# Transformer layer on eight cores: conditioning slices loaded at time zero, x in quarters behind them, the first norm spread over the first FFN group

**Trace summary.** The page is one execution under the profiler, slowest core; times in us unless marked ns, Lnnn a source line. Parts: engine busy times, 40 slices in busy tenths (PEclk is TensorE's granted clock), DMA queues, the critical chain, the costliest instruction groups (busy, mean ns, idle before and its releaser), DMA issues.

```text
span 2026.7 us, 35755 instructions; the slowest of 8 cores (2014.7 to 2026.7 us)
## 1 busy us (share of the span) xinstructions
PE 1826.9 (90%) x12580; PEld 962.0 (47%) x12580; DVE 1141.2 (56%) x2066; ACT 725.5 (36%) x1194; POOL 333.6 (16%) x418
## 2 busy tenths in 40 slices
PE   3379999999977999999999999875996999999998
PEld 0134444444436766766676554432442444444443
DVE  0365666666674555555555522882545766666666
ACT  4321111111174555665666658631317211111110
POOL 0000000000005444354445310440000000000000
PEclk9989999999978999999999999987998999999999
DMA  9730443334462102103103234059851111122105
GB/s 232 123 67 0 75 82 53 53 53 74 89 180 65 48 34 64 54 28 69 49 30 62 59 77 82 10 111 203 182 120 32 31 33 32 32 43 51 32 1 167
DMA packets 47230, 145.80 MB, mean 72 GB/s; under 512 B 5032, under 2 KB 6224, under 8 KB 40016
## 3 DMA queue, kind: packets, MB, share of 16 engines
q0 software_dynamic: 8928, 74.45, 21.5%
q1 hardware_dynamic: 38128, 69.05, 12.0%
HBM read 184.37 MB, written 33.56 MB: 108 GB/s over the span
## 4 chain that ended last, share of the span: by engine, by line
PE 80%; DMA 8%; DVE 3%; ACT 3%; issue 3%; SPq 1%; POOL 1%; DVEq 0%; ACTq 0%; POOLq 0%
PE psum L526 68%; PE psum L1055 7%; PE psum L1004 4%; DMA arena<-zgate 3%; DMA arena<-wblob 2%; DMA xspill<-arena 1%; DMA arena<-xT 1%; SPq L180 1%; PE psum L920 1%; DVE arena L1282 1%; ACT arena L1017 1%; DVE arena L660 1%; POOL arena L1281 1%; ACT arena L667 1%; PE psum L1102 0%
## 5 line engine op out<-in xcount | busy, mean ns | idle before, releaser
L526 PE MATMUL psum<-arena 128*128 128x512 bf16 (+4 forms) x8868 | 1585.8, 336 | 170.6 <-DVE arena L1348 36.5
L526 PEld LDWEIGHTS psum<-arena 128*128 128x128 bf16 (+1 forms) x8868 | 774.9, 99 | 952.1 <-issue 264.2
L731 DVE SCALAR_TENSOR_TENSOR arena<-psum,arena 128x512 f32<-128x512 f32 x704 | 479.8, 743 | 2.3 <-PE psum L526 2.0
L707 ACT ACTIVATE arena<-psum 128x512 f32<-128x512 f32 x176 | 104.9, 597 | 774.4 <-PE psum L526 450.5
L1017 ACT ACTIVATE arena<-psum 128x1024 bf16<-128x1024 f32 (+1 forms) x288 | 273.3, 975 | 133.6 <-PE psum L1004 99.8
L710 DVE TENSOR_TENSOR arena<-arena,psum 128x512 bf16<-128x512 f32 x176 | 120.9, 688 | 336.2 <-PE psum L526 332.7
L180 POOL DMA_DIRECT2D arena<-wblob x62 | 33.9, 547 | 1165.7 <-PE psum L526 1158.1
L1055 PE MATMUL psum<-arena 128*128 128x129 bf16 x2176 | 169.9, 220 | 3.9 <-DVE arena L1074 2.3
L1055 PEld LDWEIGHTS psum<-arena 128*128 128x128 bf16 x2176 | 133.8, 97 | 39.5 <-issue 28.8
L1004 PE MATMUL psum<-arena 64*128 64x256 bf16 (+1 forms) x1152 | 105.6, 268 | 16.9 <-ACT arena L1087 8.2
L1030 DVE TENSOR_TENSOR arena<-arena 128x256 bf16<-128x256 bf16 (+1 forms) x184 | 74.9, 431 | 37.4 <-ACT arena L1017 28.8
(11 more groups left out here) (75 smaller groups left out, 740.2 us busy)
## 6 DMA issues: line engine op xcount, KB each, us to landing
arena<-wblob POOLq DMA_DIRECT2D x22, 1536.0 KB, 12.7
arena<-wblob POOLq DMA_DIRECT2D x32, 1024.0 KB, 11.2
zgate<-arena SPq DMA_DIRECT2D x64, 256.0 KB, 2.4
arena<-zgate SPq DMA_DIRECT2D x64, 256.0 KB, 10.7
arena<-xT SPq DMA_DIRECT2D x4, 2048.0 KB, 27.1
xspill<-arena SPq DMA_DIRECT2D x4, 2048.0 KB, 8.6
arena<-xspill SPq DMA_DIRECT2D x8, 1024.0 KB, 19.7
outT<-arena SPq DMA_DIRECT2D x32, 256.0 KB, 2.9
```

Source lines behind the costliest of these rows:

```text
L526: e.matmul(out_ap, l, r, start=s0, stop=s1),
L707: ta = B.op("act", lambda e, sap=sap, gb=gb: e.activation(sap[:], psum[:, gb, :], AF.Silu), deps=sdeps + [tg])
L731: tx = B.op("dve", lambda e, d=d, db=db, tsl=tsl: e.scalar_tensor_tensor(xT[:, d, tsl], psum[:, db, :], hg[:, d:d + 1], xT[:, d, tsl], ALU ...
```

**Timings so far.**

- median of 3 runs: 2024.8 us (2023.7 to 2217.22)
- the profiled execution: 2028.38 us, span of its slowest core 2026.7 us
- spans of the eight cores: 2014.7 to 2026.7 us
- PE busy: 1826.9 us, 90% of the span
- ACT, DVE, POOL busy: 725.5, 1141.2, 333.6 us
- chain that ended last: PE 80%, DMA 8%, DVE 3%, ACT 3%, issue 3%
- chain by line, outside PE: wblob loads 3%, xT load 1%

**Computes.**

```python
mod = (silu(c) @ w_ada + b_ada).reshape(b, 9, d)       # adaLN: 3 sub-layers x (shift, scale, gate)
sh0, sc0, g0, sh1, sc1, g1, sh2, sc2, g2 = [mod[:, j] for j in range(9)]
h = rmsnorm(x) * (1 + sc0) + sh0                       # macaron FFN 1
x = x + 0.5 * g0 * (silu(h @ w_gate1) * (h @ w_up1)) @ w_down1
h = rmsnorm(x) * (1 + sc1) + sh1                       # differential attention || chunked gMLP
x = x + g1 * (merged(h) @ w_o)
h = rmsnorm(x) * (1 + sc2) + sh2                       # macaron FFN 2
x = x + 0.5 * g2 * (silu(h @ w_gate2) * (h @ w_up2)) @ w_down2
```

**Patch.** Ada slices 0 to 5 leave the rotation of the three slots. They get places of their own in SBUF (0 to 3 in the room of hT, 4 and 5 in room that is used later) and are issued by GpSimd without any wait, with the first two FFN groups among them; the slots' plan begins with ffn1 0, ffn1 1, ada 6. Quarter 0 of x is issued at once, quarter 1 waits for ada 3 to have landed, quarters 2 and 3 each for the quarter ahead. Statistics and application of the norm of block T are emitted just ahead of the first gate and up products of unit (0, T); the application waits for the four ada slices that lay in hT to have been used. The 128 small loads of the bias table wait for the last quarter of x. The step from g=0 to g=1 is no longer deferred, the hidden tile gets four buffers, and the scheduler's DMA model goes from 230 to 310 bytes per ns.

```diff
--- before.py
+++ after.py
@@ -226,7 +226,7 @@
             if t.sem is None:
                 t.end = s + c + (200.0 if e == "pe" else 100.0)
             else:
-                link[0] = max(link[0], s + 1500.0) + t.nbytes / 230.0
+                link[0] = max(link[0], s + 1500.0) + t.nbytes / 310.0
                 t.end = link[0] + 1000.0
             out.append(t)
             for u in t.users:
@@ -313,14 +313,9 @@
     return np.ascontiguousarray(W[:, c0:c1].reshape(8, 128, n).transpose(1, 0, 2).reshape(128, 8 * n))
 
 def slice_plan():
-    order = []
-    for i in range(4):
-        order.append(("ada", i))
-    order.append(("ffn1", 0))
-    order.append(("ada", 4))
-    order.append(("ada", 5))
-    nxt = 6
-    for g in range(1, NFG):
+    order = [("ffn1", 0), ("ffn1", 1), ("ada", 6)]
+    nxt = 7
+    for g in range(2, NFG):
         order.append(("ffn1", g))
         if nxt < 18:
             order.append(("ada", nxt))
@@ -353,7 +348,7 @@
     w_ada = inp["w_ada"][0]
     w_in = inp["w_in"][0]
     parts = []
-    for kind, i in slice_plan():
+    for kind, i in slice_plan() + [("ada", i) for i in range(6)]:
         if kind == "ada":
             a = _pk(w_ada, 512 * i, 512 * i + 512)
         elif kind in ("ffn1", "ffn2"):
@@ -430,7 +425,7 @@
     cA_d = nc.dram_tensor("cA", [128, NA], F32, kind="ExternalInput").ap()
     cB_d = nc.dram_tensor("cB", [128, NB], F32, kind="ExternalInput").ap()
     cC_d = nc.dram_tensor("cC", [32, 264], F32, kind="ExternalInput").ap()
-    wb_d = nc.dram_tensor("wblob", [128, WTOT], F32, kind="ExternalInput").ap()
+    wb_d = nc.dram_tensor("wblob", [128, WTOT + 6 * 4096], F32, kind="ExternalInput").ap()
     out_d = nc.dram_tensor("outT", [D, S], F32, kind="ExternalOutput").ap()
     scr_h = nc.dram_tensor("ebscr", [8, 384], BF16, kind="Internal")
     xs_d = nc.dram_tensor("xspill", [NT, 128, 8 * TB], F32, kind="Internal").ap()
@@ -487,14 +482,18 @@
 
         wsem = [B.new_sem("wslot") for _ in range(NSLOT)]
         W = {"next": 0, "load": {}, "rel": {}}
+        s_a0 = [B.new_sem("ada0") for _ in range(6)]
+        ada_view, ada_load = {}, {}
+
+        def ada_early(i):
+            ada_view[i] = view(H_OFF + 8192 * i if i < 4 else P_OFF + 32768 + 8192 * (i - 4), BF16, 4096)
+            ada_load[i] = B.dma("pool", ada_view[i][:], wb_d[:, WTOT + 4096 * i:WTOT + 4096 * i + 4096], s_a0[i])
 
         def w_ensure(i):
             while W["next"] <= i and W["next"] < len(plan):
                 j = W["next"]
                 assert j < NSLOT or (j - NSLOT) in W["rel"], (j, plan[j])
                 deps = W["rel"].get(j - NSLOT, []) if j >= NSLOT else []
-                if j == 0:
-                    deps = list(deps) + [x_tok[0], x_tok[1], x_tok[2]]
                 n = slice_size(plan[j][0])
                 W["load"][j] = B.dma("pool", slots[j % NSLOT][:, 0:n], wb_d[:, offs[j]:offs[j] + n],
                                      wsem[j % NSLOT], deps)
@@ -533,7 +532,17 @@
         t_cC = B.dma("sp", cC[0:32, :], cC_d, s_c)
         t_cl = [t_cA, t_cv, t_cC]
         xsem = [B.new_sem("xload") for _ in range(NT)]
-        x_tok = [B.dma("sp", xT[:, :, T * TB:(T + 1) * TB], xT_v[:, :, T * TB:(T + 1) * TB], xsem[T]) for T in range(NT)]
+        x_tok = []
+        for T in range(NT):
+            if T == 1:
+                for i in range(4):
+                    ada_early(i)
+                w_ensure(0)
+                ada_early(4)
+                ada_early(5)
+                w_ensure(1)
+            xd_ = [] if T == 0 else ([ada_load[3]] if T == 1 else [x_tok[T - 1]])
+            x_tok.append(B.dma("sp", xT[:, :, T * TB:(T + 1) * TB], xT_v[:, :, T * TB:(T + 1) * TB], xsem[T], xd_))
 
         t_const = B.op("dve", lambda e: e.memset(ones_b[:], 1.0))
         t_ebz = B.op("dve", lambda e: e.memset(ebrow[0:8, :], 0.0))
@@ -556,15 +565,19 @@
         te = B.op("act", lambda e: e.activation(ebrow[0:8, 127:383], psum[0:8, 7, 0:256], AF.Exp), deps=[tb, t_ebz])
         bank_rd[7].append(te)
         s_eb = B.new_sem("eb")
-        tw = B.dma("sp", scr_h.ap(), ebrow[0:8, :], s_eb, deps=[te])
+        tw = B.dma("sp", scr_h.ap(), ebrow[0:8, :], s_eb, deps=[te, x_tok[3]])
         t_eb = [B.dma("sp", EB2[k:k + 1, :, :], bass.AP(scr_h, 127 - k, [[0, 1], [384, 8], [1, 256]]), s_eb, deps=[tw]) for k in range(128)]
 
         mod_tok = {}
         mod_sl = []
         ada_bank = [lambda: 7]
+        ada_rd = []
 
         def ada_slice(i):
-            slot, lt = w_get(("ada", i))
+            if i < 6:
+                slot, lt = ada_view[i], ada_load[i]
+            else:
+                slot, lt = w_get(("ada", i))
             w = slot[:, 0:4096].rearrange("p (k n) -> p k n", k=8)
             bank = ada_bank[0]()
             tok = None
@@ -572,7 +585,10 @@
                 tok = mm_group(psum[:, bank, sub:sub + 1],
                                [(w[:, kc, sub * 128:(sub + 1) * 128], sc_bf[:, kc:kc + 1]) for kc in range(8)],
                                [lt, t_sc], bank, sig=(sub == 3))
-            w_release(("ada", i), [tok])
+            if i >= 6:
+                w_release(("ada", i), [tok])
+            else:
+                ada_rd.append(tok)
             t = B.op("dve", lambda e, i=i, bank=bank: e.tensor_tensor(
                 modT[:, 4 * i:4 * i + 4], psum[:, bank, 0:4], cA[:, A_BADA + 4 * i:A_BADA + 4 * i + 4], ALU.add),
                 deps=[tok] + t_cl)
@@ -670,11 +686,11 @@
                 return th
             return block
 
-        def ffn_phase(name, h_tok, hg, ada_iter, final_out, epilogue=None, early=None, init=()):
+        def ffn_phase(name, h_tok, hg, ada_iter, final_out, epilogue=None, early=None, init=(), pre=None, nhid=2):
             gu_pe = [[] for _ in range(NT)]
             w_rd = [[] for _ in range(NFG)]
             sgb = Rot([palloc(F32, TB) for _ in range(2)], init)
-            hid = Rot([palloc(BF16, 2 * TB).rearrange("p (j t) -> p j t", j=2) for _ in range(2)], init)
+            hid = Rot([palloc(BF16, 2 * TB).rearrange("p (j t) -> p j t", j=2) for _ in range(nhid)], init)
             gbanks, ubanks, dbanks = Rot([0, 1]), Rot([2, 3]), (db1 if name == "ffn1" else Rot([4, 5, 6, 7]))
             x_last = {}
             out_toks = []
@@ -743,14 +759,15 @@
             for i, (g, T) in enumerate(units):
                 cur = nxt
                 more = i + 1 < len(units)
-                defer = early is not None and more and units[i + 1] == (1, 0)
-                if more and not defer:
+                if pre is not None and more and units[i + 1][0] == 0:
+                    pre(units[i + 1][1])
+                if more:
                     nxt = open_gu(*units[i + 1])
                     emit_gu(*units[i + 1], nxt, (0,))
                 if i == 0 and early is not None:
                     early()
                 last_pe = emit_down(g, T, cur, range(0, 4))
-                if more and not defer:
+                if more:
                     emit_gu(*units[i + 1], nxt, (1,))
                 last_pe = emit_down(g, T, cur, range(4, NCH))
                 if epilogue is not None and g == NFG - 1:
@@ -759,9 +776,6 @@
                     w_release((name, g), w_rd[g])
                     if ada_iter is not None:
                         ada_iter(g)
-                if defer:
-                    nxt = open_gu(*units[i + 1])
-                    emit_gu(*units[i + 1], nxt, (0, 1))
             return rots_out(sgb, hid), out_toks
 
         s_out = B.new_sem("out")
@@ -770,12 +784,17 @@
         preset()
         db1 = Rot([4, 5, 6, 7])
         ada_bank[0] = lambda: db1.next()[1]
-        nb0 = make_norm(modT[:, 0:8], der[:, 0:8], ada_bank[0], P_OFF, nrs=4)
-        st0 = [nb0(T, [x_tok[T], t_const], [], [], phase="stats") for T in range(NT)]
-        tk = None
-        for i in range(4):
-            tk = ada_slice(i)
-        mod_finish0(0, tk)
+        nb0 = make_norm(modT[:, 0:8], der[:, 0:8], ada_bank[0], P_OFF, nrs=2)
+        h_tok0 = [None] * NT
+
+        def norm0(T):
+            info = nb0(T, [x_tok[T], t_const], [], [], phase="stats")
+            if T == 0:
+                for i in range(4):
+                    ada_slice(i)
+                mod_finish0(0, None)
+            h_tok0[T] = nb0(T, [x_tok[T], t_const], mod_tok[0], ada_rd[0:4], phase="apply", info=info)
+
         ada_next = [6]
 
         def early0():
@@ -784,8 +803,6 @@
             mod_finish0(1, tk)
 
         def ada_iter(g):
-            if g == 0:
-                return
             if ada_next[0] < 18:
                 i = ada_next[0]
                 ada_next[0] += 1
@@ -799,8 +816,8 @@
                     ada_iter(-1)
 
         po[0] = P_OFF + 14336 + 4096
-        h_tok0 = [nb0(T, [x_tok[T], t_const], mod_tok[0], [], phase="apply", info=st0[T]) for T in range(NT)]
-        nb1 = make_norm(modT[:, 24:32], der[:, 16:24], ada_bank[0], U_OFF, nsq=8)
+        norm0(0)
```

(3 more changed lines are left out.)

**Outcome.** About level: a run takes 0.5% more time than it did.

The changed kernel takes 2034.93 us (median; 2024.43 for the kernel before, beside it), a ratio of 1.005 with a 95% interval of 1.0033 to 1.0068. It is 10 us slower, where 15 us less was forecast. Some executions of either kernel fall into a slower state, in which the cores of a die show a lower granted clock; ratios and intervals here are of the other executions alone.

The account below looks back on a forecast made before the run. The prediction took DMA and the norm to bound the opening, TensorE the rest. It weighed a 10 us gain (quarter 0 starved) against 30 (even share), took 15, and forecast 2010 us, range 1993 to 2023.

Parts of the forecast that it names:

- which way the DMA engines would share: Opening: beside eight weight loads, quarter 0 of x gets about a fourth of their bytes and lands near 58 us.
- the last quarter: Opening: behind 10.5 MB of weights (66 us) and 8.4 MB of x (26 us), x's last quarter lands near 98 us.
- what follows from the late quarter: FFN group 0: about 16 us of ScalarE and VectorE chain per block; blocks start near 75, 99, 115, 130, group 1 near 140.
- The wait for group 1's weights: TensorE ahead of FFN group 1: the 13.5 us wait goes outright, since these weights are issued at time zero.
- the gain of 30 us: Opening, if x gets an even share: first product near 46 us, group 1 near 120, a gain of 30 us.
- The way out that the prediction named: Opening: quarter 0 beyond 65 us, down products tied to next statistics, norms serial; group 1 at 160, 2035 us; slower by over 2% 0.02.
- What group 1 starts earlier is what the kernel gains: Behind the opening: TensorE bounds everything, so group 1's earlier start, 10 us in the starved case, is the kernel's gain.

**Why the prediction was wrong.**

x comes in four quarters, one for each block of 512 tokens; a group is the weights of 256 hidden channels of the first FFN, and each group runs the four blocks in turn. The main cause of the slowdown is the late landing of the first quarter of x. It shares the DMA engines with nine weight loads that wait for nothing and lands at 69 us instead of 26, so that block 1's norm meets block 0's norm and products on ScalarE and TensorE. With those loads held until that quarter had landed, and nothing else changed, the kernel took 2019.17 us instead of 2034.93, 0.41% faster than the kernel before instead of 0.5% slower.

1. **Right: which way the DMA engines would share.** The prediction said that the quarter would be starved beside the weights. The term was mis-sized: near 58 us was forecast, from eight weight loads beside it of which 7.9 MB would pass first, and it lands at 67 to 70, beside nine. Of the 11.6 MB of the first 66 us (181 GB/s from 2 us on), 2.1 MB are that quarter and 0.3 MB constants, so some 9.2 MB of weights passed: x got a little less than a fourth of what the weights got. The quarter was complete only as nearly the whole queue of weights (10.5 MB) was.
2. **Right: the last quarter.** It was forecast near 98 us and lands near 100. That the total of bytes fixes this moment held.
3. **Wrong: what follows from the late quarter.** This is the step that failed. The prediction let the blocks start their FFN products near 75, 99, 115 and 130 us and group 1 near 140, as if block 1's norm could begin when its quarter is there. Blocks 0, 1 and 2 started at 86.5, 119.6 and 144.0 us. Block 1's quarter lay in SBUF from 82.5 us on, but ScalarE was still at block 0's norm, and in the fixed order of the engines block 1's column sums stand behind most of block 0's down products: ScalarE waited 7.2 us for TensorE in the middle of the squares. In the run with the first quarter ahead, block 0's products were over but for the last four (73.5 us) when block 1's quarter landed (86.8), and block 1 started at 105.1: 18 us after the landing instead of 37. The prediction also left the clock out: TensorE was at 1.2 GHz for 20 to 34 us of the opening, by core, instead of 10 to 14, and the cores with 34 us took 2 to 4 us longer to the end of group 1.
4. **The wait for group 1's weights did go**, all 13.5 us of it, as forecast. But as the prediction itself said, no fewer bytes move, and the waiting went to the front. The end of group 1 is 16.4 us later, mean of the cores, where 10 us earlier was expected. Even with the first quarter ahead, TensorE waited 14.1 us for block 1's statistics, since block 1's quarter came behind the weights, and group 1 ended at 201.6 us against 199.6 before. So the opening was no faster with the wait gone in any run but one (198.9 us, the first quarter and the norms both ahead), and the gain of 30 us that was held possible for a first product at 46 us didn't come with one at 54.3.
5. **The way out that the prediction named came true.** It said that the time would end near 2035 us if the first quarter landed beyond 65 us and the norms ran one after the other behind each other's products; it was given too little weight. All three of its conditions show: a landing at 67 to 70, a pair of block 0's down products that waits 2.1 us for block 1's statistics, and blocks 33 and 24 us apart. That it meets the measured time to the microsecond is luck in part: it had 10 us lost and kept, where 16.4 were lost by the end of group 1, 4 more in FFN 1, and 11 came back that no step foresaw.
6. **Two readings of this cause fell or were narrowed.** Telling the scheduler the true landing, with the same loads, gave 2034.37 us: the scheduler's wrong belief (it models the landing at 16.9 us) is not what costs. Emitting the four norms ahead of the first unit gave 2024.0 us with the late quarter, so part of the loss can be had back by another order; with the first quarter ahead as well it gave 2016.6, beside 2019.17 without. The spread of the norm thus costs 10.9 us where the late quarter makes block 0's unit and block 1's norm meet, and where it doesn't, about 3 us or nothing.
7. **"What group 1 starts earlier is what the kernel gains" was too simple.** The offset is 16.4 us at the end of group 1, 20.6 at the end of FFN 1 and 10 at the end. With the first quarter ahead it goes the same way: 2.0 us late, 6.7 late, and 5.3 early at the first output, so that this kernel's whole gain on the kernel before comes behind FFN 1, where the prediction saw nothing to gain. The scheduler's new DMA constant is not why 11 us came back (with the old one behind the opening: 2033.7 us). The new plan, which loads six slices of the conditioning weights (ada) outside the rotation of the slots, is one part of the change that is left; no part of it was isolated, so the cause of this stays open.

The page "DMA: Bandwidth & Descriptors" of the Trainium skill says, under "Queues, rings and completion order", that a DMA engine takes turns between the queues that have work, a packet at a time. The trace agrees: the packets that the profile counts are four times as large for the weights as for x, and x got a little less than a fourth of the weights' bytes.

**What to carry to other kernels.**

A load that is wanted first is not served first because it is issued early: beside a queue that was full from time zero it finished here when 9.2 of that queue's 10.5 MB had passed. Let the others wait for it, which here cost the weights 12 us of start and took 15.8 us off the changed kernel. Where no bytes are saved, ask where a wait that is removed will turn up again: here it went from the weights of group 1 to the second quarter of x. And before work is spread between units, look whether the pieces that meet on one engine are in its fixed order the way the data really arrive.

**What the runs showed of the hardware.**

The two queues seem to share by packets and not by bytes. Here is the DMA view of the changed kernel from 0 to 67 us, about when the first quarter of x is complete (queue, kind: packets, MB, share of 16 engines):

```profile
q0 software_dynamic: 1130, 9.36, 84.6%
q1 hardware_dynamic: 1364, 2.36, 13.5%
```

GpSimd's weights (q0) go in packets of 9.36 MB / 1130, about 8 KB. A quarter of x (q1, issued by SyncE) is 2.1 MB in packets of about 2 KB, some 1024 of them, as its rows are 512 float32 long. Less some 0.27 MB of constants, q1 has moved that quarter, so 1130 packets of weights had passed when some 1024 of x were through: about one for one. In the kernel before, from 0 to 20 us, while its first two weight slices ran:

```profile
q0 software_dynamic: 282, 2.09, 71.3%
q1 hardware_dynamic: 613, 0.84, 15.7%
```

Less the constants, q1 moved 0.57 MB of x, some 280 packets of 2 KB, beside 282 of weights. Both fit turns of one packet each, in which the queue with packets a fourth as large gets about a fourth of the bytes. The sizes of the packets are the same in both kernels, so no run here tells this from a fixed share of the bytes.
